# Two attention layers as one pipeline of slots over the heads

### What does this kernel compute?

```
q, k, v = split(h @ wqkv, 3)                    # 8 heads, each of two halves of 64
q, k = rms_norm(q), rms_norm(k)                 # over 64 elements
q, k = apply_rope(q), apply_rope(k)             # latent tokens only
keys, vals = concat([ctx_k, k]), concat([ctx_v, v])   # latent tokens: 128 cached + 256 own
s  = einsum('bqhmd,bshmd->bhmqs', q, keys) * 64 ** -0.5
pr = softmax(s, axis=-1)
pr = pr[:, :, 0] - lam * pr[:, :, 1]
o  = einsum('bhqs,bshe->bqhe', pr, vals)
out = rms_norm(o, subln) * (1 - lam_init) @ wo
```

### Which lines change?

The three blocks of `da` become one. For each of the 8 heads there are three slots, one for q, one for k, one for v; a slot s also holds the scores of unit s-3 and the turn and output product of unit s-4. The weight slabs come in the order q, k, v for two heads at a time. The projections have one bank (`PROJ`), copied by ScalarE in the same slot; the small sums and rotations share one bank (`SHARED`), each waiting for the reader of the one before; the output product is written into the last quarter of the bank that holds the turned probabilities, and copied per unit. The first products with wo (`FILL`) stand in the last five slots. The modulation's products of layer 0 are spread over the slots, and the cached keys are turned in slot 1. The maximum of both halves is one instruction instead of two, and the wo products take the banks 0, 1, 2 and 4.

```
-        def first_unit(pe, u):
+        def first_unit(pe, u, b=6):
...
-            phase(f"qkv{layer}", [2] * 8 + [3] * 4, lambda u: cols(I["da_wqkv"][j], u * SLAB))
+            order = [4 * part + u for u in range(4) for part in range(3)]
+            phase(f"qkv{layer}", [5, 1, 1] * 4, lambda u: cols(I["da_wqkv"][j], order[u] * SLAB))
...
+            units = [(h, t) for h in range(KT) for t in range(TT)]
+            N, TILES, RUNS = len(units), 2 * KT, 7 * KT // 2
+            BEHIND = 3
+            LAST = N + BEHIND + 1
+            PROJ, ADA, SCORES, TURNED, SHARED = 0, 1, (2, 4), 6, 7
+            OUT = slice(TT * P, TT * P + P)
+            OUT_BANKS = (0, 1, 2, 4)
+
...
+            def pe_project(pe, e, ks):
+                h, part = divmod(e, 2)
+                u = start + 3 * (h // 2) + part
+                if ks[0] == 0:
+                    if h % 2 == 0:
+                        has_slab(pe, u)
+                    wait(pe, "acc_taken", run_of(h, part) - 1)
+                for kk in ks:
+                    if e == 0:
+                        has_h(pe, kk)
+                    at = (h % 2) * P
+                    mm = nc.tensor.matmul(bank(PROJ, TOK), slab[:, u % SLOTS, kk, at:at + P], hT[:, kk],
+                                          start=kk == 0, stop=kk == KT - 1)
+                if ks[-1] == KT - 1:
+                    mm.then_inc(run_done, 1)
...
+            def pe_work(pe, s, second):
+                h, part = divmod(s, 3)
+                if h >= KT:
+                    return
+                if part < 2:
+                    pe_project(pe, 2 * h + part, (5, 6, 7) if second else (0, 1, 2, 3, 4))
+                elif h % 2 == 0:
+                    pe_values(pe, h, 1 if second else 0, tuple(range(KT)))
+                else:
+                    pe_values(pe, h, 2, (4, 5, 6, 7) if second else (0, 1, 2, 3))
+            def pe_sum(pe, e):
+                wait(pe, "head_sq", e + 1)
+                share(pe, "head_log", e + 1)
+                done(nc.tensor.matmul(bank(SHARED, TOK), K["blocks"], sq[:, e % 2], start=True, stop=True), "head_sum")
...
+            def pe_scores(pe, i):
+                h, t = units[i]
+                ks, vb = keys(t)
+                wait(pe, "roped", 2 * h + 2)
+                wait(pe, "kout_ready", 1)
+                wait(pe, "exp_done", 2 * (i - 1))
+                for m in range(2):
+                    r = slice(HD * m, HD * m + HD)
+                    mm = nc.tensor.matmul(bank(SCORES[i % 2] + m, P * len(vb)), q[r, h, t * P:(t + 1) * P],
+                                          k[r, h, ks], start=True, stop=True)
+                done(mm, "scores")
+            def pe_turn(pe, i):
+                wait(pe, "pr_ready", i + 1)
+                wait(pe, "o_ready", i)
+                for b in range(width(i) // P):
+                    mm = nc.tensor.transpose(bank(TURNED, TT, P)[:, b], pr[:, i % 2, b * P:(b + 1) * P], K["ident"])
+                done(mm, "pr_turned")
+            def pe_out(pe, i):
+                h, t = units[i]
+                vb = keys(t)[1]
+                wait(pe, "prT_ready", i + 1)
+                wait(pe, "acc_taken", run_of(h // 2 * 2 + 1, 2) if t else run_of(h // 2 * 2, 2))
+                for b, w in enumerate(vb):
+                    mm = nc.tensor.matmul(psum[:, TURNED, OUT], v[:, w, h * P:(h + 1) * P], prT[:, i % 2, b * P:(b + 1) * P],
+                                          start=b == 0, stop=b == len(vb) - 1)
+                done(mm, "pv_done")
...
+            FILL = {24: ((0, (0, 1, 2, 3, 4)),), 25: ((1, (0, 1, 2, 3, 4)),), 26: ((0, (5,)), (1, (5,))),
+                    27: ((2, (0, 1, 2, 3, 4, 5)),), 28: ((0, (6,)), (1, (6,)), (2, (6,)), (3, (0, 1, 2, 3, 4, 5, 6)))}
...
+            def act_raw(act, e):
+                h, part = divmod(e, 2)
+                act.wait_ge(run_done, runs + run_of(h, part))
+                wait(act, "head_norm", e - 1)
+                done(nc.scalar.activation(raw[:, e % 2], bank(PROJ, TOK), ACT.Copy), "acc_taken")
+                wait(act, "acc_taken", run_of(h, part))
+                wait(act, "head_sum", e - 1)
+                done(nc.scalar.activation(sq[:, e % 2], raw[:, e % 2], ACT.Square), "head_sq")
...
+            def act_exp(act, i):
+                n, x = width(i), neg[:, i % 2]
+                wait(act, "max_ready", i + 1)
+                wait(act, "pr_ready", i - 1)
+                for m in range(2):
+                    done(nc.scalar.activation(probs[:, i % 2, m, 0:n], bank(SCORES[i % 2] + m, n), ACT.Exp, scale=SCALE,
+                                              bias=x[:, 2 + m:3 + m], accum_out=total[:, i % 2, m:m + 1]), "exp_done")
...
+            def act_out(act, i):
+                h, t = units[i]
+                wait(act, "pv_done", i + 1)
+                done(nc.scalar.activation(o[:, h, t * P:(t + 1) * P], psum[:, TURNED, OUT], ACT.Copy), "o_ready")
...
+            TURN_AT = (11, 23)
+            def summed_at(s):
+                return {25: KT - 2, 28: KT - 1}.get(s, s // 3 - 3 if s % 3 == 0 and 3 <= s // 3 <= KT else None)
+            def squared_at(s):
+                return s // 3 - 2 if s % 3 == 0 and s // 3 >= 2 else None
+            LOADS = (0, 1, 2, 3, 4, 5, "w", 6, "w", "w", 7, 8, 9, "w", 10, "w", "w", 11, 12, 13, "w", 14, "w", 15)
...
+                    wait(sp, "acc_taken", RUNS)
                     sp.dma_start(O["new_da_v"][0, j].rearrange("t h d -> t (h d)"), v[:, 0])\
                         .then_inc(sem("kv_stored"), 16)
+                    wait(sp, "kout_ready", 3)
+                    sp.dma_start(O["new_da_k"][0, j].rearrange("t h d -> t (h d)"), kout).then_inc(sem("kv_stored"), 16)
+                    load_phase(sp, wo, following)
+                    wait(sp, "kv_stored", 32)
 
...
+                    whole = tuple(range(KT))
+                    for s in range(LAST + 1):
+                        h, part = divmod(s, 3)
+                        pe_work(pe, s, False)
+                        if s == 1:
+                            pe.wait_ge(sem("cache_in"), cache_loads[0])
+                            for b in range(2):
+                                for n in range(4):
+                                    mm = nc.tensor.transpose(bank(2 + b, 4, P)[:, n], kc[:, (4 * b + n) * P:(4 * b + n + 1) * P],
+                                                             K["ident"])
+                                done(mm, "keys_turned")
+                        if at_slot(s, BEHIND + 1) is not None:
+                            pe_turn(pe, at_slot(s, BEHIND + 1))
+                        if summed_at(s) is not None:
+                            pe_out_sum(pe, summed_at(s))
+                        if part in (1, 2) and h < KT:
+                            pe_sum(pe, 2 * h + part - 1)
+                        if at_slot(s, BEHIND) is not None:
+                            pe_scores(pe, at_slot(s, BEHIND))
+                        pe_work(pe, s, True)
+                        for g, ks in FILL.get(s, ()):
+                            pe_wo(pe, g, ks)
+                        if s == LAST:
+                            pe_context(pe, 0)
+                            pe_context(pe, 1)
+                        if part in (1, 2) and h < KT:
+                            pe_partner(pe, 2 * h + part - 1)
+                        if at_slot(s, BEHIND + 1) is not None:
+                            pe_out(pe, at_slot(s, BEHIND + 1))
+                        if more and part < 2 and h < KT:
+                            first_unit(pe, FIRST_GROUP + 2 * h + part, ADA)
+                        if more and s in TURN_AT:
+                            first_turn(pe, 1 + TURN_AT.index(s), mod_rows, ADA, SLAB)
+                    for g in range(4):
+                        pe_wo(pe, g, (KT - 1,))
+                    for g in range(4, KT):
+                        pe_wo(pe, g, whole)
+                        stat_pe(pe, g - 4, hT)
+                    for kk in range(4, KT):
+                        stat_pe(pe, kk, hT)
 
...
+                    for s in range(LAST + 1):
+                        h, part = divmod(s, 3)
+                        if more and s in TURN_AT:
+                            first_rows(act, 1 + TURN_AT.index(s), mod_rows, ADA)
+                        if part == 2 and h < KT and h % 2 == 0:
+                            act_values(act, h, 0)
+                        if at_slot(s, BEHIND + 1) is not None:
+                            act_turned(act, at_slot(s, BEHIND + 1))
+                        if s == 2:
+                            for b in range(2):
+                                wait(act, "keys_turned", b + 1)
+                                ins = nc.scalar.activation(k[:, 4 * b:4 * b + 4, TOK:TOK + PAST], bank(2 + b, 4, P), ACT.Copy)
+                            ins.then_inc(sem("kout_ready"), 1)
+                        if summed_at(s) is not None:
```

(217 more changed lines are left out.)

169 lines of the change are left out of this document (15 added, 154 removed).

### What did one profiled run look like?

The page is one execution under the profiler, slowest core; times in us unless marked ns, Lnnn a source line. Parts: engine busy times, 40 slices in busy tenths (PEclk is TensorE's granted clock), DMA queues, the critical chain, the costliest instruction groups (busy, mean ns, idle before and its releaser), DMA issues. The chain is left out here.

```text
span 2705.4 us, 51674 instructions
## 1 busy us (share of the span) xinstructions
PE 2478.0 (92%) x21864; PEld 1988.5 (74%) x21864; DVE 1113.1 (41%) x2087; ACT 880.6 (33%) x1611; POOL 313.6 (12%) x307
## 2 busy tenths in 40 slices
PE   4998889999898888888899999989999999789999
PEld 2566569998576777776699985448999767459999
DVE  2124344332504657653434334534333321734443
ACT  1224433332212444341333223523333232623332
POOL 0000020100003334330210100002111000011111
PEclk7999989999899999999899999998999999989999
DMA  8651156565221000001565641126666323024441
GB/s 275 202 171 63 33 177 195 189 197 157 59 94 53 8 13 8 8 10 34 172 201 186 194 152 47 51 64 201 202 193 195 109 79 108 1 78 126 128 131 60
DMA packets 310246, 312.75 MB, mean 116 GB/s; under 512 B 14306, under 2 KB 308012, under 8 KB 309932
## 3 DMA queue, kind: packets, MB, share of 16 engines
q1 hardware_dynamic: 302784, 304.09, 35.4%
q10 hardware_dynamic: 7276, 5.95, 0.7%
HBM read 305.55 MB, written 4.46 MB: 115 GB/s over the span
## 5 line engine op out<-in xcount | busy, mean ns | idle before, releaser
L633 PE MATMUL psum<-parts 128*128 128x384 f32 x6144 | 1118.0, 340 | 42.2 <-POOL parts L715 42.2
L633 PEld LDWEIGHTS psum<-parts 128*128 128x128 f32 x6144 | 1074.7, 190 | 89.3 <-issue 45.0
L729 DVE TENSOR_TENSOR parts<-slab,parts 128x2048 fp32r<-128x2048 f32 x128 | 293.4, 2292 | 208.5 <-ACT parts L675 208.5
L675 ACT ACTIVATE parts<-slab 128x2048 fp32r<-128x2048 f32 x128 | 244.8, 1912 | 374.7 <-PE psum L633 368.4
L438 DVE SCALAR_TENSOR_TENSOR xT<-psum,mod,xT 128x128 f32<-128x128 f32 x320 | 118.0, 412 | 431.8 <-PE psum L633 280.8
L721 POOL TENSOR_TENSOR parts<-room_mlp,parts 128x384 fp32r<-128x384 f32 x128 | 130.0, 1015 | 878.9 <-DVE room_mlp L739 878.9
L850 PE MATMUL psum<-hT,slab 128*128 128x384 f32 x512 | 177.5, 502 | 8.8 <-DVE hT L420 8.8
L739 DVE TENSOR_TENSOR room_mlp<-hT 128x384 f32<-128x384 f32 x128 | 71.4, 558 | 246.6 <-ACT hT L680 246.6
L680 ACT ACTIVATE hT<-psum 128x384 f32<-128x384 f32 x128 | 63.0, 492 | 327.7 <-PE psum L633 327.7
L850 PEld LDWEIGHTS psum<-hT,slab 128*128 128x128 f32 x512 | 98.5, 195 | 78.8 <-issue 18.3
L715 POOL TENSOR_TENSOR parts<-hT,parts 128x384 fp32r<-128x384 f32 x32 | 31.8, 1000 | 1032.7 <-ACT parts L706 1032.7
(11 more groups left out here) (268 smaller groups left out, 3114.4 us busy)
## 6 DMA issues: line engine op xcount, KB each, us to landing
slab<-in_mlp_w SPq DMA_DIRECT2D x128, 1024.0 KB, 5.4
ada_slab<-in_ada_w SPq DMA_DIRECT2D x96, 1024.0 KB, 7.7
slab<-in_da_wqkv SPq DMA_DIRECT2D x24, 1024.0 KB, 5.2
slab<-in_rwkv_wrkv SPq DMA_DIRECT2D x12, 1024.0 KB, 5.4
slab<-in_da_wo SPq DMA_DIRECT2D x8, 1024.0 KB, 5.3
slab<-in_swa_wqkv SPq DMA_DIRECT2D x6, 1024.0 KB, 5.1
slab<-in_rwkv_wo SPq DMA_DIRECT2D x4, 1024.0 KB, 5.4
slab<-in_swa_wo SPq DMA_DIRECT2D x4, 1024.0 KB, 5.3
```

The source lines that it names most:

```text
L633: mm = nc.tensor.matmul(out, x(a), y(b), start=first and n == 0, stop=last and n == 2)
L675: nc.scalar.activation(w[:, r % 2, 0], slab[:, g % SLOTS], ACT.Copy).then_inc(sem("hi_ready"), 1)
L729: nc.vector.tensor_tensor(w[:, r % 2, 1], slab[:, (start + r) % SLOTS], w[:, r % 2, 0].bitcast(F32), ALU.subtract).then_inc(split_ready, 1)
```

### How fast was the old version?

| | |
|---|---|
| median of 3 runs | 2709.53 us (2705.73 to 2713.18) |
| the profiled execution | 2707.18 us, span 2705.4 us |
| TensorE matmuls busy | 2478.0 us, 92% |
| TensorE weight loads busy | 1988.5 us, 74% |
| VectorE busy | 1113.1 us, 41% |
| ScalarE busy | 880.6 us, 33% |
| GpSimd busy | 313.6 us, 12% |
| mean granted TensorE clock | 0.965 |

### What did the forecast say?

TensorE was taken to bound the two layers except in the attention stage, where each unit's chain left it idle. 41 us filled plus 7 from the clock less 20 lost gave 28 us, so 2681 us, range 2664 to 2699.

### What happened to the run time?

New time over old: 0.9892, so faster.

The changed kernel takes 2680.89 us (median of 4 runs, 2679.95 to 2684.19), against 2710.98 us for the kernel before (4 runs). The ratio is 0.9892, 95% interval 0.9878 to 0.9906: about 30 us faster. The profiled execution took 2681.02 us, its span is 2679.2 us against 2705.4 us.

A forecast was written before the change was run, and what follows sets the result against it.

The forecast's parts named there:

- TensorE idle time filled: Attention stages of layers 0 and 3: projections of later heads fill 20.7 us of idle TensorE per layer, 41 us in all.
- The limit of the stage: Attention stage: one unit's chain holds too little TensorE work to fill its latency; largest named wait 10.5 us, on VectorE.
- The clock: Attention stages, granted 0.91 and 0.96: a busier TensorE holds it near 1.0, 7 us more gained.
- The slots: Pipeline slots of layers 0 and 3: an estimated 6 us lost per layer, judged from layer 2's pipeline.
- the strongest way to be slower: All 48 slots stall 1 us on ScalarE's late projection copy and the one bank: 2724 us; slower by over 0.3%: 0.05.
- The drain: Behind the last head of layers 0 and 3, little is left to fill with: 4 us lost per layer.

### Why the prediction came near, and which terms were off

The prediction was 2681 us, from 41 us of TensorE idle time filled in the two attention stages, 7 us from a better clock, and 20 us lost in slots and drains. The time is 2680.89 us against 2710.98 before. That the total agrees so closely is luck: the sum forecast 28 us for the two layers, and in the traces they gained 21.2.

**Main cause.** In the kernel before, the attention stages of layers 0 and 3 lasted 80 us each with TensorE busy for 59. About 14 of the 20.7 idle us per layer lay inside the 24 units, where VectorE set the pace: in the middle of the stage it was busy for 45.0 of 50 us and waited 1.6. The other 6 to 7 us lay at the two ends, between the blocks that the change joins. The change puts projections of later heads into that time, and products with wo into the last units' chains. With one more 0.53 us step on VectorE per unit, the old order took 34.6 us more and the new one 9.7 us more. Both halves are needed, and the drain weighs most: with 18 products with wo per layer moved from the drain to its end, the kernel took 2703.2 us, so all that interleaving and joined blocks then gained was 7 us, and in the traces the two layers together were only 1.9 us shorter than before.

**The limit of the stage** was put down to a latency chain with too little TensorE work in it, with VectorE's combination as the largest wait. The consequence (idle TensorE that other work can fill) was right; by the trace the mechanism is throughput of VectorE more than latency, though no run separates the two. The row to read was VectorE's busy share in the middle of the stage, 90%; the mean over the stage's 80 us, of which it was busy for 55.25, hides it. The ends of the stage, a third of the idle time, were counted as part of the units' chain.

**The clock**, 7 us forecast. Busy time in the two layers fell by 4.6 and 0.9 us, 5.5 in all, which clock and spacing share. The granted clock of the whole layers rose only from 0.96 and 0.97 to 0.97 and 0.98; the drains stand at 0.90 and 0.94, the slots at 0.99.

**The slots**, 6 us lost per layer forecast. Layer 0 lost 6.1, layer 3 12.5. This term was the furthest off, by 6.5 us in layer 3. It was taken as one figure for both layers, though only layer 0 has the modulation's matmuls behind each projection. Without them TensorE comes back to the one projection bank before ScalarE, which takes the copy only behind two exponentials, has emptied it: nine waits, 8.2 us. With two banks in layer 3 the kernel took 9.7 us less. The prediction named this wait, as the strongest way to be slower at 1 us in each of 48 slots, but counted it as equal in both layers; layer 0 has none of it. A second one of the same kind was not seen at all: the output product of odd heads' v slots needs a v tile that was projected in the same slot, whose copy stands behind the exponentials; 5.5 us in each layer, 4.1 of them in the slots and 1.4 in the drain. Moving that copy ahead took 8.5 us off. So layer 0's 6.1 us agree with the forecast by luck: they are 4.1 us of the unseen wait and 1.7 us for the modulation's weights, and nothing of the wait that the estimate was taken from.

**The drain**, 4 us per layer forecast, 7.1 and 5.8 measured: 4.9 us short in all. With the slots, 31.5 us were lost where the sum had 20.

**Left out of the sum** was idle time outside the attention stage of the old order, where TensorE was called the bound: 2.9 us in the projection stage of layer 0, 2.0 us there and 0.7 us in the output stage in layer 3. The new slots' losses already contain what they have of this kind, so these 5.6 us offset part of the misses. The 3 us that TensorE idles in the last 50 us of layer 0's old stages are not of this kind: they are the start of a 7.9 us wait for the MLP's first input, which both kernels have.

**In all** the two layers gained 21.2 us where the sum had 28. The other 5.0 us between the traces lie outside, nearly all of them in one place: the untouched stretch from the first MLP of layer 0 to layer 3 took 1783.7 us in the kernel before and 1783.1 in the old order with the doubled step, and 1777.5 to 1779.2 in all five kernels with the new order. About 3.5 us of it open in three places of about 3 us each, from 1319, 1627 and 1667 us on in the kernel before: its granted clock there was 0.50, 0.59 and 0.52, and 1.00, 0.95 and 1.00 around the same products in the changed kernel. Why the clock was lower there in one kernel and not in the other, no run here says. The medians differ by 30.1 us and the profiled spans by 26.2, which is within the spread of the kernel before (2705.7 to 2713.2). These two differences, 5.0 and 3.9 us, make up for the 6.8 us that the layers fell short, and neither was forecast.

The Trainium skill (PSUM — Partial Sum Buffer, Engine vs sequencer instructions) states that ScalarE, VectorE and GpSimd take their queues strictly in order. The trace agrees: the copy of v whose source was complete at 2219.3 us started at 2220.6, right behind the exponentials ahead of it.

### What carries over to other kernels?

A stage bound by VectorE beside one bound by TensorE is worth interleaving, but the gain is the idle time less the new waits; price those slot by slot, with each engine's fixed order: for every bank and every operand that a slot uses, ask what stands ahead of its copy in the copying engine's queue. A copy that TensorE needs soon belongs ahead of long work that is needed a slot later. The chain of the last units comes out at the end of every such pipeline; keep work that depends only on earlier heads to fill it, since here that decided 22.3 of the 30 us gained.

### What did the hardware show that was not expected?

A longer wait of TensorE cost twice. With the last step of each combination done twice, the 24 units of a layer in the old order held 12.7 us more of VectorE work and grew from 59.6 and 58.5 to 78.6 and 78.5 us, while the mean granted clock fell from 0.91 and 0.97 to 0.74. The same 264 matmul records then kept TensorE busy for 57.0 us instead of 45.8 and 44.2, and VectorE waited 4 to 5 us more for scores. That the clock accounts for the rest of the growth is argued from these rows; no run changed the clock alone. In the drain of layer 0 without the products that fill it the clock was 0.69, against 0.90 with them in place. All are means over stretches at the two levels of 1.2 and 2.4 GHz. The Trainium skill (TensorE: Matmul & The Clock Gate, What's actually happening) describes a gate that sets the clock by how busy the array has been; the rows agree, as the clock was lowest where TensorE was busy for 56.96 of 78.6 and 20.82 of 33 us. But busy time alone does not give it: the drain of layer 3 was granted 0.94 with TensorE busy for 24.22 of 30 us, and 1.00 with 24.23 of 30 us in the kernel with two projection banks.
